# Convolution module: single-tile sums between tap products, eight taps moved from TensorE to VectorE, the first normed tile carried through alone

## The diff under test

Four taps fewer of tile 7 and two fewer of tiles 5 and 6 run on TensorE. The sums for the first mean stand one at a time between groups of taps of tiles 5 and 6, and the other twelve sums between pairs of taps of tile 7; ScalarE builds the diagonals between its squares accordingly. VectorE centres the first six tiles with two chain steps after each. The second mean is subtracted straight from PSUM, without ScalarE's copy to SBUF. After the norm, tile 0 is scaled and gated before other tiles are scaled; from tile 1 on ScalarE instead of VectorE computes the affine term `zi`.

```diff
-TAPS = [0, 0, 0, 14, 18, 24, 24, 20]
+TAPS = [0, 0, 0, 14, 18, 22, 22, 16]
...
 TensorE
-                for i in range(3, 7):
-                    taps(i)
+                def squares_of(i):
+                    w.wait_ge(*at("csq", i))
+                    token_sums(var, tmp[i % 4], one, i == 0, i == NT - 1).then_inc(
+                        *did(("vs", i), *((("sum", "var", 0),) if i == NT - 1 else ())))
+
+                def mean_of(i):
+                    w.wait_ge(*at("cen", i))
+                    p = token_sums(mean, cv[i], one, i == 4, i == NT - 1)
+                    if i == NT - 1:
+                        p.then_inc(*did(("sum", "mean", 1)))
+
+                taps(3)
+                taps(4)
                 b = bank(("mean", 0), XB)
-                for i in range(4):
+                for i, (t, k0, k1) in enumerate(((5, 0, 8), (5, 8, 16), (5, 16, K), (6, 0, 6))):
+                    taps(t, k0, k1)
                     w.wait_ge(*at("cv", i))
                     p = token_sums(b, cv[i], one, i == 0, i == 3)
                 p.then_inc(*did(("sum", "mean", 0)))
-                taps(7, 0, 8)
+                taps(6, 6, 14)
                 w.wait_ge(*at("mean", 0))
                 spread(("mw", 0), small("mean", 0), XB)
-                taps(7, 8)
+                taps(6, 14)
                 mean, var = bank(("mean", 1), XB), bank(("var", 0), XB)
-                for i in range(NT):
-                    if i >= 4:
-                        w.wait_ge(*at("cen", i))
-                        p = token_sums(mean, cv[i], one, i == 4, i == NT - 1)
-                        if i == NT - 1:
-                            p.then_inc(*did(("sum", "mean", 1)))
-                    w.wait_ge(*at("csq", i))
-                    token_sums(var, tmp[i % 4], one, i == 0, i == NT - 1).then_inc(
-                        *did(("vs", i), *((("sum", "var", 0),) if i == NT - 1 else ())))
+                for i in range(4):
+                    taps(7, 2 * i, 2 * i + 2)
+                    squares_of(i)
+                for i in range(4, NT):
+                    taps(7, 4 * i - 8, 4 * i - 6)
+                    mean_of(i)
+                    taps(7, 4 * i - 6, 4 * i - 4)
+                    squares_of(i)
                 w.wait_ge(*at("mean", 1))
-                spread(("mw", 1), small("mean", 1), CB)
+                spread(("mw", 1), small("mean", 1), XB)
...
 ScalarE
-                for _ in diagonal:
-                    pass
-                sqrt_table()
+                first = sum(TAPS[:7])
                 for i in range(NT):
-                    w.wait_ge(*at("cen", i))
-                    if i >= 4:
-                        w.wait_ge(*at("vs", i - 4))
-                    A(tmp[i % 4], cv[i], ACT.Square).then_inc(*did(("csq", i)))
+                    diagonals_to(first + (2 * i if i < 4 else 4 * i - 8) + len(diags) - 1)
+                    if i == 0:
+                        sqrt_table()
+                    square(i)
...
-                w.wait_ge(*at("cen", NT - 1))
-                widen(rs[1], ("mw", 1), ("mu", 1))
                 round_weights("p2", 0, ahead=0)
                 for i in range(NT + 1):
                     if i < NT:
+                        t = ps("t", i % 2)
                         w.wait_ge(*at("cn", i))
-                        if i >= 3:
-                            w.wait_ge(*at("cy", i - 3))
-                        A(ps("t", i % 3), cv[i], ACT.Tanh, bias=cols(hlb, i), scale=cols(hg, i)).then_inc(*did(("cyt", i)))
+                        if i >= 2:
+                            w.wait_ge(*at("cy", i - 2))
+                        A(t, cv[i], ACT.Tanh, bias=cols(hlb, i), scale=cols(hg, i)).then_inc(*did(("cyt", i)))
+                        if i:
+                            A(tmp[i % 4], cv[i], ACT.Identity, bias=cols(hlb, i), scale=cols(hg, i)).then_inc(*did(("zi", i)))
...
 VectorE
                 until(3)
-                more(8)
+                more(10)
                 w.wait_ge(*at("sum", "mean", 0))
...
                 until(5)
-                more(6)
                 w.wait_ge(*at("sum", "mw", 0))
-                for i in range(HALF):
+                for i in range(HALF + 2):
                     centre(i)
-                for i in range(HALF, NT):
+                    more(2)
+                for i in range(HALF + 2, NT):
                     until(i)
                     centre(i)
-                    more(3)
+                    more(2)
...
                 less_mean(0)
+                scaled(0)
+                own()
+                TS(tmp[0], cv[0], cols(hg, 0), cols(hlb, 0), MUL, ADD).then_inc(*did(("zi", 0)))
                 less_mean(1)
-                zi = tmp
-                w.wait_ge(*at("sum", "vw", 0))
-                for i in range(NT + 2):
-                    if i < NT:
-                        w.wait_ge(*at("cl", i))
-                        TT(cv[i], cv[i], ps("vw", 0), MUL).then_inc(*did(("cn", i), *((("free", "vw", 0),) if i == NT - 1 else ())))
-                        own()
-                        w.wait_ge(*at("sum", "var", 0))
-                        TS(zi[i % 4], cv[i], cols(hg, i), cols(hlb, i), MUL, ADD).then_inc(*did(("zi", i)))
-                        if i + 2 < NT:
-                            less_mean(i + 2)
-                    if 0 < i <= NT:
-                        j = i - 1
-                        w.wait_ge(*at("cyt", j))
-                        w.wait_ge(*at("zi", j))
-                        STT(cv[j], ps("t", j % 3), 1.0, zi[j % 4], ADD, MUL).then_inc(
-                            *did(("cy", j), *((("free", "t", j % 3),) if j >= NT - 3 else ())))
-                    if i > 1:
-                        low(6 + i, cv[i - 2], ("cv", i - 2))
+                gated(0)
+                scaled(1)
+                less_mean(2)
+                low(8, cv[0], ("cv", 0))
+                for i in range(1, NT):
+                    if i + 1 < NT:
+                        scaled(i + 1)
+                    gated(i)
+                    if i + 2 < NT:
+                        less_mean(i + 2)
+                    low(8 + i, cv[i], ("cv", i))
```

More of the change, by code:

```diff
@@ L726, in conformer @@
                 p.then_inc(*did(("sum", "mean", 0)))
-                taps(7, 0, 8)
+                taps(6, 6, 14)
                 w.wait_ge(*at("mean", 0))
                 spread(("mw", 0), small("mean", 0), XB)
-                taps(7, 8)
+                taps(6, 14)
                 mean, var = bank(("mean", 1), XB), bank(("var", 0), XB)
-                for i in range(NT):
-                    if i >= 4:
-                        w.wait_ge(*at("cen", i))
-                        p = token_sums(mean, cv[i], one, i == 4, i == NT - 1)
-                        if i == NT - 1:
-                            p.then_inc(*did(("sum", "mean", 1)))
-                    w.wait_ge(*at("csq", i))
-                    token_sums(var, tmp[i % 4], one, i == 0, i == NT - 1).then_inc(
-                        *did(("vs", i), *((("sum", "var", 0),) if i == NT - 1 else ())))
+                for i in range(4):
[6 more added lines that the diff above has]
+                    squares_of(i)
                 w.wait_ge(*at("mean", 1))
-                spread(("mw", 1), small("mean", 1), CB)
+                spread(("mw", 1), small("mean", 1), XB)
                 w.wait_ge(*at("var"))
-                for n in range(3):
+                for n in range(2):
                     bank(("t", n), XB)
@@ L1179, in conformer, with diagonals_to, square @@
                 diagonal = diagonals()
+                def diagonals_to(n):
+                    while built[0] < min(n, len(tap_list)):
+                        next(diagonal)
+                        built[0] += 1
+                built = [0]
+                def square(i):
+                    w.wait_ge(*at("cen", i))
+                    if i >= 4:
+                        w.wait_ge(*at("vs", i - 4))
+                    A(tmp[i % 4], cv[i], ACT.Square).then_inc(*did(("csq", i)))
                 for i in range(NT):
@@ L1193, in conformer @@
                     if i == 5:
-                        for _ in diags:
-                            next(diagonal)
-                for _ in diagonal:
-                    pass
-                sqrt_table()
+                        diagonals_to(len(diags))
+                first = sum(TAPS[:7])
                 for i in range(NT):
-                    w.wait_ge(*at("cen", i))
-                    if i >= 4:
-                        w.wait_ge(*at("vs", i - 4))
-                    A(tmp[i % 4], cv[i], ACT.Square).then_inc(*did(("csq", i)))
+                    diagonals_to(first + (2 * i if i < 4 else 4 * i - 8) + len(diags) - 1)
+                    if i == 0:
+                        sqrt_table()
+                    square(i)
                 w.wait_ge(*at("varv"))
@@ L1862, in conformer, with centre @@
                         more(8)
+                HALF, N = NT // 2, P * NT
```

(34 more changed lines are left out.)

## The computation

```python
def conformer_conv_module(u, w_pw1, b_pw1, dw_w, dw_b, ln_g, ln_b, w_pw2, b_pw2):
    h = u @ w_pw1 + b_pw1
    a, g = jnp.split(h, 2, axis=-1)
    h = a * jax.nn.sigmoid(g)
    h = causal_depthwise_conv(h, dw_w, dw_b)          # 31 taps
    h = jax.nn.silu(layernorm(h, ln_g, ln_b))
    return h @ w_pw2 + b_pw2
```

## The kernel as it stood

| | before |
|---|---|
| profiled execution, own time / span | 2669.86 / 2668.0 us |
| PE busy | 2570.2 us (96%) |
| DVE busy | 1337.6 us (50%) |
| ACT busy | 929.7 us (35%) |
| POOL busy | 1047.2 us (39%) |
| mean granted TensorE clock | 0.974 |
| chain that ended last | PE 85%, DVE 11%, ACT 3%, issue 1% |

### Its profile

The page is one execution under the profiler, slowest core; times in us unless marked ns, Lnnn a source line. Parts: engine busy times, 40 slices in busy tenths (PEclk is TensorE's granted clock), DMA queues, the critical chain, the costliest instruction groups (busy, mean ns, idle before and its releaser), DMA issues.

```text
span 2668.0 us, 29315 instructions
## 1 busy us (share of the span) xinstructions
PE 2570.2 (96%) x11859; PEld 2099.5 (79%) x11859; DVE 1337.6 (50%) x2010; ACT 929.7 (35%) x1537; POOL 1047.2 (39%) x480
## 2 busy tenths in 40 slices
PE   7989999899999998999999899999999999999999
PEld 6778878788888887878888688887766677788887
DVE  6665666465556686475545642224355554422222
ACT  3424334222224384322223232223455553222221
POOL 4333333454444410554444444443222223544443
PEclk9989999899999997999999899999999999999999
DMA  4111221354543210355433133222111112222322
GB/s 149 48 48 64 71 65 61 104 175 165 164 160 103 95 32 8 111 175 164 158 112 101 66 102 96 95 96 87 64 48 48 48 48 94 87 95 95 100 98 87
DMA packets 70982, 252.56 MB, mean 95 GB/s; under 512 B 8000, under 2 KB 8512, under 8 KB 70848
## 3 DMA queue, kind: packets, MB, share of 16 engines
q1 hardware_dynamic: 58752, 210.27, 24.1%
q10 hardware_dynamic: 12096, 40.42, 4.6%
HBM read 248.56 MB, written 2.10 MB: 94 GB/s over the span
## 4 chain that ended last, share of the span: by engine, by line
PE 85%; DVE 11%; ACT 3%; issue 1%; ACTq 0%; DVEq 0%
PE ps L486 24%; PE ps L488 24%; PE ps L487 24%; PE ps L502 2%; DVE tmpm L1362 2%; DVE arena L1362 1%; PE ps L563 1%; PE ps L629 1%; DVE XL L1371 1%; PE ps L705 1%; PE ps L707 1%; PE ps L706 1%; DVE arena L1633 1%; PE ps L532 1%; PE ps L631 1%
## 5 line engine op out<-in xcount | busy, mean ns | idle before, releaser
L2051 POOL TENSOR_TENSOR WL<-raw,WH 128x1024 fp32r<-128x1024 f32 x391 | 952.6, 2440 | 1320.4 <-ACT WH L878 1313.6
L486 PE MATMUL ps<-XH,WH 128*128 128x512 f32 x3160 | 1252.4, 396 | 42.0 <-DVE XL L1362 15.6
L487 PE MATMUL ps<-XL,WH 128*128 128x512 f32 x3160 | 1238.1, 392 | 0.0
L488 PE MATMUL ps<-XH,WL 128*128 128x512 f32 x3160 | 1238.0, 392 | 0.0
L486 PEld LDWEIGHTS ps<-XH,WH 128*128 128x128 f32 x3160 | 599.8, 190 | 177.3 <-issue 15.2
L488 PEld LDWEIGHTS ps<-XH,WL 128*128 128x128 f32 x3160 | 598.1, 189 | 127.1
L487 PEld LDWEIGHTS ps<-XL,WH 128*128 128x128 f32 x3160 | 599.4, 190 | 123.9 <-issue 1.9
L878 ACT ACTIVATE WH<-raw 128x1024 fp32r<-128x1024 f32 x306 | 321.7, 1056 | 668.9 <-PE ps L488 475.8
L1362 DVE SCALAR_TENSOR_TENSOR arena<-arena,ps 128x512 f32<-128x512 f32 x88 | 60.5, 687 | 327.2 <-ACT arena L1079 296.2
L2049 POOL CAST WH<-raw 128x1024 fp32r<-128x1024 f32 x85 | 94.9, 1116 | 278.9 <-PE ps L488 254.6
L1362 DVE SCALAR_TENSOR_TENSOR h<-ps,der,h 128x512 f32<-128x512 f32 x104 | 77.4, 750 | 160.1 <-PE ps L488 159.9
(11 more groups left out here) (246 smaller groups left out, 2050.6 us busy)
## 6 DMA issues: line engine op xcount, KB each, us to landing
raw<-in_w SPq DMA_DIRECT2D x394, 512.0 KB, 3.6
arena<-in_w_mod ACTq DMA_DIRECT2D x72, 512.0 KB, 4.1
o_out<-h SPq DMA_DIRECT2D x8, 256.0 KB, 2.0
h<-in_x SPq DMA_DIRECT2D x4, 256.0 KB, 7.4
h<-in_x ACTq DMA_DIRECT2D x4, 256.0 KB, 7.3
raw<-in_w SPq DMA_DIRECT2D x2, 256.0 KB, 4.2
arena<-in_c ACTq DMA_DIRECT2D x1, 512.0 KB, 4.8
vec<-in_vec ACTq DMA_DIRECT2D x1, 295.5 KB, 10.2
```

Source lines behind the costliest of these rows:

```text
L486: e.matmul(b, wh, XH[:, x, :], start=i == 0, stop=False)
L487: e.matmul(b, wh, XL[:, x, :], start=False, stop=False)
L488: p = e.matmul(b, wl, XH[:, x, :], start=False, stop=i == len(slots) - 1)
L2051: e.tensor_tensor(lo, x, hi.bitcast(F32), SUB).then_inc(*did(("split", c)))
```

## Forecast, written ahead of the run

Between the convolution's projections TensorE's taps and sums were taken as the limit, not VectorE; sums ending 13 to 14 us earlier and net 1 us from tile 0 made about 14.5 us less: 2657 us, range 2651 to 2668.

## On the chip

The edit hardly moved the run time (-0.22%).

The change made the kernel faster by 0.22%: median 2666.3 us (2663.93 to 2670.07) against 2671.2 us, 20 runs each; ratio 0.9978, 95% interval 0.9972 to 0.9985. That is 4.9 us where 14.5 were forecast. The profiled execution took 2666.92 us. Over all measurements 13 of the 83 timed runs of the kernel before took 2677.3 to 2680.7 us and the others at most 2674.2; none of the 13 was traced.

The account below looks back on a forecast made before the run.

Parts of the forecast that it names:

- VectorE's wait for the first mean: Convolution, tiles 5 and 6: the four sums behind the first mean end near 997.5 us instead of 1012.6; idle was 19.81 us.
- VectorE's longer chains: Between the convolution's projections: VectorE's chains grow eight steps, about 0.65 us each; last centring near 1029 us, not 1039.7.
- The strongest way to the other side: Tile 7's taps: sums between tap pairs halve the clock, 42 us instead of 22, end near 2676; slower by over 0.2%: 0.06.
- End of the sums: TensorE before the second projection: twelve sums spread among the last sixteen taps at full clock end 13 to 14 us earlier.
- Tile 0 straight through: From first scaled tile to second projection: about 3 us less, some 2 us given back as tiles follow more slowly; net 1.
- The sum: Whole kernel: the terms together make it about 14.5 us shorter, 2657 us; faster by over 0.2% given 0.83.

## Afterwards

### Why the prediction was wrong in size

The prediction was right that the kernel gets faster and, in the main, why; it was wrong in how much of that reaches the end: 14.5 us forecast, 4.9 measured.

The main cause of the gain is that the sums over features no longer hold up VectorE and for the most part no longer run alone on TensorE, with eight taps fewer there: with the end of the norm put back as before, the convolution and the two feed-forward blocks behind it were still 10.65 of 11.42 us faster than before the change (980.57 and 979.80 against 991.22 us). What each of these three brings was not measured apart. The main cause of the small total is TensorE's clock in the attention mixer, which the change does not touch: it took 409.20 us instead of 402.80, with 10.2 us at half clock, behind a thin stretch of TensorE, that the trace before did not have; they account for 4.9 of the 6.40 us. This loss does not belong to the change: 2.8 us of surplus matmuls in the unchanged kernel, ahead of the mixer, brought the same 10.2 us there and made it 9.7 us slower. With only the affine term put back on VectorE, the changed kernel was traced at full clock behind that stretch, and the mixer took 404.08 us. With 1.4 us of surplus matmuls the changed kernel became 4.0 us faster; that its fast runs lack the half-clock stretch is not shown, as none of them was traced.

Point by point:

- **VectorE's wait for the first mean.** Forecast: the four sums end near 997.5 us, not 1012.6. Measured: the mean was scaled at 999.18 us, in a run whose taps began 1.66 us later than before. The idle time in front of it fell from 19.81 to 3.44 us. Right.
- **VectorE's longer chains.** Forecast: last centring near 1029 us instead of 1039.7. Measured: 1030.48, or 1028.8 with the later start taken off. Right.
- **Clock between taps.** The strongest way to the other side was that sums between pairs of taps pull the clock to half. They did not: it was 1.00 from 952 to 1030 us, and a sum with its pair of taps took 2.28 us (1015.79 to the next at 1018.07). It fell only among the five sums that have no taps between them.
- **End of the sums.** Forecast: 13 to 14 us earlier. Measured: the variance was formed at 1035.73 instead of 1045.82 us, 11.75 us earlier with the later start taken off. The step took all twelve sums as spread among taps and at full clock. Five of them stand in a row behind the last tap; the last two of these took 1.69 and 1.70 us (by the spacing of their rows) where 0.91 were counted, and TensorE waited 0.70 us for the first square.
- **Tile 0 straight through.** Forecast: 3 us won up to the first matmul of the module's second projection, 2 lost as the tiles follow more slowly, 3.25 us apart; net 1 us won. Measured: from the variance to that matmul 10.39 us instead of 12.41, so 2.0 won (1.75 of it from the first scaled tile on: 6.92 us instead of 8.67). The tiles follow 3.40 us apart, for each low half (the smaller part of a tile's split, made on VectorE) stands behind three ScalarE operations, and the projection took 50.8 us instead of 45.0: 5.8 lost, not 2. TensorE's rows show 4.0 us of new waits in it, 1.5 for low halves and 2.5 for split weights (the longest 2.13 us), and the weights were not foreseen. So this term was wrong in the module: 3.8 us lost instead of 1 won. With the old end of the norm put back alone the projection took 45.8 us.
- **Behind the module.** Not in the forecast. The kernel before waited there 3.35 us for VectorE's addition to `h`, and so did the changed kernel with the old end of the norm (3.34 us); with the new end the wait was 0.54 us. The lead grew again from 8.0 us at the end of the projection to 11.42 us behind the two feed-forward blocks. There the new end is 0.8 us ahead of the old one: near the forecast 1 us, but by luck.
- **The sum.** The step that failed is the last one, "in sum about 14.5 us less". At the end of the module 8.0 us were left of it: 1.8 were missing at the end of the sums, 1.0 at the first matmul and 3.8 in the projection. The larger miss is that it let every microsecond won in the module arrive at the end of the program. Of the 11.42 us behind the two blocks 6.40 went in the mixer. With 1.65 us lost ahead of the module and 0.47 behind the mixer, the traced executions end 2.9 us apart (2668.0 and 2665.1 us); the medians lie 4.9 us apart.

The ScalarE rows behind the 3.40 us, from the changed kernel: tanh, affine term, high half of the tile before, and then VectorE's low half, which waited for it.

```profile
1046.61 0.78 ACT L1238 ACTIVATE ps<-arena,der 128x512 f32<-128x512 f32 x1 [1.36 <-DVE arena L1927]
1047.33 0.80 ACT L1240 ACTIVATE tmpm<-arena,der 128x512 f32<-128x512 f32 x1
1048.03 0.61 ACT L1244 ACTIVATE XH<-arena 128x512 fp32r<-128x512 f32 x1
```

```profile
1048.68 0.69 DVE L1395 TENSOR_TENSOR XL<-arena,XH 128x512 fp32r<-128x512 f32 x1 [0.91 <-ACT XH L1244]
1049.29 0.68 DVE L1927 TENSOR_TENSOR arena<-arena,ps 128x512 f32<-128x512 f32 x1
```

What stays open: what sets the moment at which the mixer is reached, relative to the clock's changes. Both traces of the changed kernel agree to 0.1 us in the mixer. Surplus work of 0.7, 1.4 and 2.1 us did not move the total in proportion (medians 2666.83, 2662.31 and 2667.44 us), and in the trace with the smallest of them the half-clock stretch began 0.26 us nearer to the thin part.

The Trainium skill, page "TensorE: Matmul & The Clock Gate", section "What's actually happening", says that the window of the monitor which sets this clock runs free and does not reset when a kernel starts. The traces fit that: the same instructions in the mixer, with the same pauses (0.49 and then 1.42 or 1.43 us), were followed by half clock after the change and by full clock before it.

### What to carry to other kernels

Short products with one column can cost less between long matmuls on TensorE than in a row behind them: here the clock stayed at 1.00 with two taps (six matmuls) between two sums, and fell among the last five, which stood alone; a sum took 0.9 us at 1.00 and 1.7 us at 0.50. A stage that starts earlier need not end earlier by as much: here the second projection started 13.8 us earlier, counted from the start of the module, and ended 8.0 us earlier, with 4.0 us of new waits for tiles and weights in it. Forecast a gain inside a module as a gain of that module; before carrying it to the end of the program, look for later stretches in which TensorE is thin, since reaching them at another moment can take or give more than a small change is worth. Where two versions differ by less than that, compare the traces by stretch and not only the totals, and add a microsecond of surplus work to one of them to see how much the total moves by itself.

### What the runs showed of the hardware

- Adding 2.8 us of work to TensorE cost 9.7 us, and adding 1.4 us gained 4.0: the time is no steady function of the work. In the first case the trace shows why: the thin stretch in the mixer, followed by full clock before, was then followed by 10.2 us at half clock; in the changed kernel the same cost 4.9 us of the mixer.
- VectorE's affine operation from SBUF to SBUF took 1.46 us for tile 0 while GpSimd's split of weights ran beside it (from 1038.76 us for 2.34 us), 1.85 us for tile 0 in the kernel before beside a split of 2.51 us, and 0.55 us for tile 1 in the kernel that leaves the term on VectorE, with no GpSimd instruction beside it.
